# The gates' stage dissolved into the first pair of the mixers, merging's first gate weights rounded in the last pair, and another order of tiles in the second attention

**Profiler page.** How to read it: one execution, slowest core, us unless ns; L and a number is a source line. 1 busy time by engine, 2 the same in 40 slices (tenths; PEclk the granted TensorE clock), 3 DMA queues, 4 the chain that set the end, 5 groups by cost and what they waited for, 6 DMA issues and landing times. The chain is left out here.

```text
span 2068.4 us, 27731 instructions
## 1 busy us (share of the span) xinstructions
PE 1828.9 (88%) x9200; PEld 1461.7 (71%) x9200; DVE 1230.9 (60%) x1982; ACT 998.4 (48%) x1356; POOL 296.9 (14%) x510
## 2 busy tenths in 40 slices
PE   1589999999999999799999899459999999999970
PEld 0368888989898899666666444348787777877760
DVE  4634445435563555455555332468888888888856
ACT  2125445535663465322111132137777777877754
POOL 0210000001110111100000011112222222222104
PEclk9779999997999899899999999669999999999985
DMA  7124112101000001565555511249999999999946
GB/s 277 29 70 178 31 42 62 31 11 32 8 25 11 12 1 32 158 159 150 145 144 133 213 61 61 102 144 379 396 399 399 398 399 398 399 399 399 396 162 244
DMA packets 238253, 366.49 MB, mean 177 GB/s; under 512 B 27329, under 2 KB 125641, under 8 KB 238033
## 3 DMA queue, kind: packets, MB, share of 16 engines
q1 hardware_dynamic: 224722, 315.52, 44.3%
q0 software_dynamic: 7200, 26.22, 3.4%
q10 hardware_dynamic: 6240, 23.60, 2.8%
HBM read 327.53 MB, written 37.78 MB: 177 GB/s over the span
## 5 line engine op out<-in xcount | busy, mean ns | idle before, releaser
L2237 DVE TENSOR_TENSOR w_lo<-room,w_hi 128x2048 fp32r<-128x2048 f32 x102 | 233.2, 2286 | 34.2 <-ACT w_hi L2135 34.2
L837 PE MATMUL at_O<-at_v,at_PT 128*128 128x64 f32 x1632 | 212.1, 276 | 0.0
L2135 ACT ACTIVATE w_hi<-room 128x2048 fp32r<-128x2048 f32 x102 | 195.1, 1913 | 26.6 <-DMA room<-in_w_exp_down_dram 21.1
L837 PEld LDWEIGHTS at_O<-at_v,at_PT 128*128 128x128 f32 x1632 | 206.6, 199 | 0.4
L2237 DVE TENSOR_TENSOR w_lo<-wup,w_hi 128x2048 fp32r<-128x2048 f32 x68 | 155.7, 2293 | 60.2 <-ACT w_hi L2135 60.2
L907 ACT ACTIVATE at_PT<-at_T 128x512 f32<-128x512 f32 (+3 forms) x231 | 110.7, 495 | 161.1 <-PE at_T L812 157.7
L2135 ACT ACTIVATE w_hi<-wup 128x2048 fp32r<-128x2048 f32 x68 | 130.2, 1917 | 106.1 <-DMA wup<-in_w_exp_up_dram 84.8
L1077 DVE CUSTOM_DVE_ANT_0 at_X<-at_S,room 128x128 f32<-128x128 f32 (+3 forms) x192 | 138.7, 723 | 55.4 <-PE at_S L803 53.9
L958 ACT ACTIVATE at_X<-at_X,at_low 128x128 f32<-128x128 f32 (+3 forms) x192 | 143.0, 745 | 15.4 <-DVE at_low L1077 14.3
L732 PE MATMUL at_S<-h_hi,mix_hi 128*128 128x512 f32 x352 | 138.9, 395 | 4.3 <-DVE mix_lo L997 4.3
L812 PE MATMUL at_T<-ident,at_X 128*128 128x128 f32 x848 | 133.6, 283 | 7.0 <-DVE at_v L1027 3.5
(11 more groups left out here) (321 smaller groups left out, 3918.7 us busy)
## 6 DMA issues: line engine op xcount, KB each, us to landing
wup<-in_w_exp_up_dram SPq DMA_DIRECT2D x34, 2048.0 KB, 10.7
room<-in_w_exp_down_dram SPq DMA_DIRECT2D x34, 2048.0 KB, 11.2
wgate<-in_w_exp_gate_dram SPq DMA_DIRECT2D x17, 2048.0 KB, 11.6
room<-in_w_exp_gate_dram SPq DMA_DIRECT2D x17, 2048.0 KB, 11.6
expert_rows<-mod_ffn ACTq DMA_DIRECT2D x34, 512.0 KB, 6.2
mix_raw<-in_w_in_dram SPq DMA_DIRECT2D x32, 512.0 KB, 4.4
mg_wada<-in_w_ada_dram SPq DMA_DIRECT2D x32, 512.0 KB, 4.1
wada<-in_w_ada_dram SPq DMA_DIRECT2D x4, 2048.0 KB, 26.4
```

What stands on the lines that cost most here:

```text
L837: last = pe.matmul(out[:, 0:HD], a.PT[n % 2][:, off:off + P], v[:, 2 * ((u.k0 + off) // P) + b, :], start=(off == 0), stop=(off + P >= u.nk))
L2135: act.activation(w_hi[n][:, part], raw[:, part], ACT.Copy).then_inc(hi_done, 1)
L2237: dve.tensor_tensor(w_lo[n][:, part], raw[:, part], w_hi[n][:, part].bitcast(F32), ALU.subtract).then_inc(lo_done, 1)
```

**Timings so far.**

| | before |
|---|---|
| median of 3 runs (lowest, highest) | 2071.3 us (2070.83, 2074.09) |
| the profiled execution: time / span | 2070.19 / 2068.4 us |
| mean granted TensorE clock, share of full speed | 0.935 |
| busy: PE / DVE / ACT / POOL | 88% / 60% / 48% / 14% |
| gates' stage, first to last instruction | 94.1 to 128.9 us |
| mixers, first projection to last store | 132.9 to 851.6 us |
| merge, first load and first matmul | 854.6 and 863.6 us |

**Computes.**

```python
proj = h @ w_in[l]
q_a, kv_a, gl_a, qkv_b, f_b, mg = jnp.split(proj, IN_SPLITS, axis=-1)
g_a = jax.nn.sigmoid(gl_a).reshape(B, S, NSA_HEADS, 3)
y_a = nsa_attention(...)            # g_a[0]*compressed + g_a[1]*selected + g_a[2]*window
F = jnp.cumsum(jax.nn.log_sigmoid(f_logit.astype(jnp.float32)), axis=1).transpose(0, 2, 1)
...                                 # fox: softmax(q k / 8 + F_query - F_key) @ v
def compress_blocks(kv, pe, w1, w2):
    blocks = kv[:, :, idx] + pe
    hid = jax.nn.gelu(jnp.einsum('bgnld,lde->bgne', blocks, w1))
    return hid @ w2
g_merge_a, g_merge_b = jnp.split(jax.nn.sigmoid(mg), 2, axis=-1)
mixed = (g_merge_a * (y_a @ w_o_nsa[l]) + g_merge_b * (y_b @ w_o_fox[l])) @ w_out[l]
```

**Patch.**

1. The function `gates_and_forget` goes. Its buffers become views of the attention's own tiles, and its steps are called from the mixers: the projection of gates and forget logits ahead of the first pair's items, the transposes of the logits after item 0 (keys), those of the forget logarithms after item 1 (queries), and the 32 matmuls of the compressed branch's positions two at a time between the steps of item 2 (values). The first two items' weights are loaded ahead of `cmp_w1`.
2. Two more items (pair 8) are the first gate weights of merge. They are loaded and split during pair 7. Merge begins with the second column's loads, then the first column's `w_o`, then `ya` and `yb` in halves.
3. The units of an nsa head take the tiles in the order 6, 0, 1, 2, 3, 4, 5, 7.

The diff, cut to its core:

```diff
+NSA_TILES = (6, 0, 1, 2, 3, 4, 5, 7)
...
+        self.items += [Item(8, m) for m in range(2)]
...
-                    self.units += [Unit(pair, h, i, br) for i in TILES for br in (SEL, WIN)]
+                    self.units += [Unit(pair, h, i, br) for i in NSA_TILES for br in (SEL, WIN)]
...
-        for pair in range(7):
+        for pair in range(8):
             halves = [(item, [k]) for item in self.items_of(pair + 1)[:2] for k in PARTS]
...
+    def project_positions(l):
+        if l == 0:
+            pe.wait_ge(m.cmp_step, 2)
+            pe.wait_ge(m.w1_loaded, 32)
+            pe.wait_ge(m.w1_cleared, 2)
+        last = pe.matmul(m.pec_ps, early.w1[:, l, :], m.pe_cols[:, l:l + 1], start=(l == 0), stop=(l == CMP_LEN - 1))
...
     def project(item):
...
+                if item.j == 2:
+                    for l in range(2):
+                        project_positions((half * ND + k) * 2 + l)
...
     def hook(pair):
         for item in plan.items_of(pair):
             project(item)
+            if item.j == 0:
+                turn_logits()
+            if item.j == 1:
+                turn_forget()
...
+    turn_positions()
+    project_small()
     hook(0)
...
+            for item in plan.items[:2]:
+                load(item)
+            for part, x in ((LOW, d["cmp_w1_k"]), (HIGH, d["cmp_w1_v"])):
+                sp.dma_start(early.w1[part, :, part], x[0].rearrange("l d e -> d l e")).then_inc(a.small.w1_loaded, 16)
+            load(plan.items[2])
+            sp.wait_ge(a.small.step, 9)
+            sp.dma_start(fsum_dram, a.small.fT).then_inc(a.small.stored, 16)
+            sp.wait_ge(a.small.stored, 16)
             load_decay(0)
-            load(plan.items[2])
...
-                if pair == 7:
-                    sp.wait_ge(a.w_lo_done, 2 * len(plan.items))
-                    for m in range(2):
-                        sp.dma_start(w.raw[m][:, :, :], d["w_in"][0, :, C_MG + m * D:C_MG + m * D + P]
-                                     .rearrange("(k p) n -> p k n", p=P)).then_inc(w.merge_loaded, 16)
...
 # merge: SP
+            sp.sem_inc(loaded[0], 32)
+            load_merge_weights(sp, d, w_gate[1], w_o[1], 1, loaded[1])
             load_merge_weights(sp, d, None, w_o[0], 0, loaded[0])
-            for y, source in ((yaT, ya_dram), (ybT, yb_dram)):
-                sp.dma_start(y[:, :, :], source.rearrange("(k p) n -> p k n", p=P)).then_inc(y_loaded, 16)
+            for h, half in enumerate(halves):
+                for y, source in ((yaT, ya_dram), (ybT, yb_dram)):
+                    sp.dma_start(y[:, :, half], source.rearrange("(k p) n -> p k n", p=P)[:, :, half]
+                                 ).then_inc(y_loaded[h], 16)
...
 # merge: PE, ahead of a column's gate matmuls; the two waits now stand ahead of its w_o matmuls
-                pe.wait_ge(loaded[s], r * 64 + 64)
...
-                pe.wait_ge(y_loaded, 32)
+                pe.wait_ge(loaded[s], r * 64 + 64)
+                pe.wait_ge(y_loaded[h], 32)
...
 # merge: ACT
-            act.wait_ge(loaded[0], 64)
-            split(0)
+            act.sem_inc(w_hi_done, 1)
...
 # merge: DVE
-            split_w(0, 0)
+            dve.sem_inc(w_lo_done, 1)
```

More of the change, by code:

```diff
@@ L333, in _ @@
                     last.then_inc(turned, 1)
[L338 to L463, removed]
@@ L471 @@
 TILES = tuple(range(NT))
+NSA_TILES = (6, 0, 1, 2, 3, 4, 5, 7)
 PIECES = 4
+NG = 3 * NSA_HEADS
+NS = NG + FOX_HEADS
 PARTS = (slice(0, ND // 2), slice(ND // 2, ND))
@@ L494, in __init__ @@
         grp, q = (pair - 4) // 2, pair - 4
-        if pair < 4:
+        if pair == 8:
+            self.parts = [(slice(0, P), C_MG + kind * D)]
+        elif pair < 4:
             column = {"q": C_QB, "k": C_KB, "v": C_VB}[kind] + pair * P
@@ L648, in wait_for_chunk, with __init__ @@
     eng.wait_ge(a.out[a.plan.owner[c]], a.plan.counts[c])
+class Small:
+    def __init__(self, a, early, sem):
+        self.early, self.w = early, early.w_small
+        self.w_hi, self.w_lo = (q[:, 0:ND * NS].rearrange("p (k n) -> p k n", n=NS) for q in a.q)
+        self.turned_logits, self.zero, self.fT = a.X[3][0:NS, :], a.X[0][0:FOX_HEADS, :], a.X[2][0:FOX_HEADS, :]
+        spare, at = a.PT[1], 0
+        views = []
+        for n in (FOX_HEADS, FOX_HEADS, FOX_HEADS, NG):
+            views.append(spare[:, at:at + NT * n].rearrange("p (t n) -> p t n", n=n))
+            at += NT * n
+        self.f, self.fneg, self.fln, self.gexp = views
+        self.pe_cols, self.valid = spare[:, at:at + CMP_LEN], spare[:, at + CMP_LEN:at + CMP_LEN + 1]
+        self.pe_ps, self.pec_ps = a.O[1][:, 0:CMP_LEN], a.O[1][:, HD:HD + 1]
+        self.logits = a.O[0][:, 0:NT * NS].rearrange("p (t n) -> p t n", n=NS)
+        self.tl = [t[0:NS, :] for t in a.T]
+        self.fps = [t[0:FOX_HEADS, :] for t in a.T]
+        (self.projected, self.copied, self.made, self.multiplied, self.aexp, self.step, self.turned, self.stored,
+         self.cmp_step, self.w1_loaded, self.w1_cleared, self.w_split) = (
+            sem(f"g_{n}") for n in ("projected", "copied", "made", "multiplied", "exp", "step", "turned", "stored",
+                                    "cmp_step", "w1_loaded", "w1_cleared", "w_split"))
 class Mixers:
@@ L692, in __init__ @@
         self.proj = {A: sem("at_proj_a"), V: sem("at_proj_d")}
+        self.small = Small(self, early, sem)
     def values(self, pair):
@@ L722, in mixers_pe, with turn_positions, project_small, turn_logits @@
 def mixers_pe(pe, g, a, h_hi, h_lo):
-    plan, early = a.plan, a.early
+    plan, early, m = a.plan, a.early, a.small
+    def turn_positions():
+        pe.wait_ge(early.small_loaded, 48)
+        pe.wait_ge(early.cmp_loaded, 64)
+        pe.transpose(m.pe_ps, early.pe_rows[:, :], g.ident[0:CMP_LEN, 0:CMP_LEN]).then_inc(m.cmp_step, 1)
+    def project_small():
+        pe.wait_ge(m.w_split, 2)
+        for half in range(2):
+            cols = slice(half * 512, (half + 1) * 512)
+            for k in range(ND):
+                pe.matmul(m.tl[half], m.w_hi[:, k, :], h_hi[:, k, cols], start=(k == 0), stop=False)
+                pe.matmul(m.tl[half], m.w_hi[:, k, :], h_lo[:, k, cols], start=False, stop=False)
+                last = pe.matmul(m.tl[half], m.w_lo[:, k, :], h_hi[:, k, cols], start=False, stop=(k == ND - 1))
+            last.then_inc(m.projected, 1)
+    def turn_logits():
+        pe.wait_ge(m.copied, 2)
+        for i in range(NT):
+            last = pe.transpose(m.logits[:, i, :], m.turned_logits[:, i * P:(i + 1) * P], g.ident[0:NS, 0:NS])
+        last.then_inc(m.multiplied, 1)
+    def turn_forget():
+        pe.wait_ge(m.step, 7)
+        for i in range(NT):
+            last = pe.transpose(m.fps[i // 4][:, (i % 4) * P:(i % 4 + 1) * P], m.fln[:, i, :], g.ident[:, :])
+        last.then_inc(m.turned, 1)
+    def project_positions(l):
[4 more added lines that the diff above has]
+        last = pe.matmul(m.pec_ps, early.w1[:, l, :], m.pe_cols[:, l:l + 1], start=(l == 0), stop=(l == CMP_LEN - 1))
+        if l == CMP_LEN - 1:
+            last.then_inc(m.cmp_step, 1)
     def project(item):
@@ L734, in project @@
                 last = pe.matmul(out[:, cols], lo[:, k, :], h_hi[:, k, cols], start=False, stop=(k == ND - 1))
-            last.then_inc(a.projected, 1)
+                if k == ND - 1:
+                    last.then_inc(a.projected, 1)
+                if item.j == 2:
+                    for l in range(2):
+                        project_positions((half * ND + k) * 2 + l)
     def turn_values(pair, staged):
+        if pair == 0:
+            pe.wait_ge(m.step, 9)
         for half in range(2):
@@ L873, in mixers_act, with split_small, copy_small, exp_small @@
 def mixers_act(act, a):
-    plan = a.plan
+    plan, m = a.plan, a.small
+    def split_small():
+        act.wait_ge(m.early.small_loaded, 48)
+        act.activation(m.w_hi, m.w[:, :, :], ACT.Copy).then_inc(m.w_split, 1)
+        act.wait_ge(m.cmp_step, 1)
+        act.activation(m.pe_cols, m.pe_ps, ACT.Copy).then_inc(m.cmp_step, 1)
+    def copy_small():
+        for half in range(2):
+            act.wait_ge(m.projected, half + 1)
+            act.activation(m.turned_logits[:, half * 512:(half + 1) * 512], m.tl[half], ACT.Copy).then_inc(m.copied, 1)
+    def exp_small():
+        act.wait_ge(m.multiplied, 1)
+        act.activation(m.gexp, m.logits[:, :, 0:NG], ACT.Exp, scale=-1.0).then_inc(m.aexp, 1)
+        act.wait_ge(m.step, 3)
+        act.activation(m.fln, m.fneg, ACT.Exp).then_inc(m.aexp, 1)
+        act.wait_ge(m.aexp, 2)
+        act.activation(m.fln, m.fln, ACT.Ln, bias=1.0).then_inc(m.aexp, 1)
+    def copy_positions():
+        act.wait_ge(m.cmp_step, 3)
+        act.activation(m.early.pec[:, :], m.pec_ps, ACT.Copy).then_inc(m.cmp_step, 1)
     def split(item, parts=PARTS):
@@ L943, in hook @@
             output(item)
+            if item.j == 0:
+                exp_small()
+            if item.j == 2:
+                copy_positions()
```

(60 more changed lines are left out.)

**Estimate beforehand.** TensorE was taken to bound all three places, each with a stretch idle or at half clock. From 2071.3 us: gates -14, merge +3, tiles -7, giving 2053 us, range 2042 to 2063; faster by over 0.2%: 0.90.

**Outcome.** Faster: a run takes 1.0% less time than it did.

The changed kernel took 2052.48 us (median of 4 runs, 2040.27 to 2054.63) against 2071.07 us before (2069.90 to 2074.09): a ratio of 0.9896, 95% interval 0.9855 to 0.9936. The profiled execution had a span of 2049.5 us against 2068.4 us, 18.9 us less, and TensorE's mean granted clock rose from 0.935 to 0.941.

The account below looks back on a forecast made before the run.

Parts of the forecast that it names:

- The gates' gain: From the gates' projection to the first item: items follow at once, giving 10 to 16 us, likeliest 14.
- what comes back: In the gates' stretch: two sets of transposes, about 2.5 us, and position pieces, 7.5 us or 13.65 us at most.
- The lower price named for the pieces: Position pieces between the value matmuls: 0.116 us each, as value-weighing matmuls take at full clock, 7.5 us together.
- Merge's part: Merge's opening: first gate matmul starts near 854.8 instead of 863.6, but a loss of 2 to 5 us, likeliest 3.
- The new wait: Merge's second column: VectorE's split ends near 886.9 against 884.5, TensorE waits some 10 us and restarts at half clock.
- The tiles' order: Openings of the nsa pairs: tile 6's longer scores fill TensorE's wait; clock drop goes at one or two, 7 us.

**Why the prediction was right, and where its steps were off.**

The main cause of the gain is the first part, the gates' stage taken into the first pair. With that part alone the kernel took 2054.75 us against 2069.64, 14.9 of the 18.6 us that the whole change gained; in the traces of the whole change the second pair's projection starts 17.83 us earlier, and no other part of the change lies ahead of it. TensorE had spent 25.1 us from the end of the gates' projection to the first item: 7.2 us on two sets of transposes and the waits for them, 13.65 us on position matmuls at 0.213 us a piece, 4.3 us waiting for the first weights' low part. Now the weights are ready when that projection ends, only 8.9 us of matmuls come back, and the first item starts at full clock (its first seven matmuls had taken 3.0 us, where seven take 1.6 at full clock). These parts are read from the traces; of them only the place of the position matmuls was tried by itself.

The time of the whole was forecast at 2053 us and measured at 2052.48. That the two agree to half a microsecond is luck: three terms made up the forecast, all three were off, and the errors cancelled. By the traces the gates gave 3.8 us more than forecast, merge lost 2.3 us more, and the tiles' order gave 1.3 us less; the four runs themselves lie 14 us apart.

- The gates' gain was put at 14 us (10 to 16) and measured 17.8 in the traces. The mechanism held; the term mis-sized is what comes back. The lower price named for the pieces, 0.116 us, was the right one (0.115), and the transposes cost 1.5 us, not 2.5. With that price the prediction's own terms come to 25.1 - 2.5 - 7.5 + 1.5 = 16.6 us, so its upper end of 16 was set too low, and the measured gain lies outside the range of this term. A likeliest value between that price and the old one of 0.213 us was too careful: between large matmuls at full clock there was no sign of half clock. With the matmuls in one piece the clock fell to half in the midst of them, and the stretch took 3.9 us longer.
- Merge's part was forecast to lose 3 us (2 to 5), since VectorE weighs two pieces of `w_ada` before it makes the second column's low part, and these pieces would now land last. The new wait was forecast at some 10 us and was 10.04; the second column starts 2.4 us later, counted from the mixers' end, as forecast. Its restart at half clock adds 2.8 us (the column takes 20.30 us instead of 17.47), so the trace shows 5.3 us lost against the kernel before. Against kernels in which merge's part alone was put back it is 3.8 us with the tiles in the order 0 to 7 and 3.9 us with the new order; by the medians it is 2.7 us (2057.47 against 2054.75) and 4.9 us (2052.48 against 2047.61), with runs that overlap in both. That `w_ada` is the cause was shown by moving it ahead of the second halves of y: the wait fell from 10.04 to 3.62 us, and the opening of merge, from the end of the mixers' last transposes to its third column, from 56.6 to 49.3 us. The Trainium skill, "TensorE: Matmul & The Clock Gate", section "HAM oscillation — how this bites in real kernels", describes bursts of matmuls that start at the low clock again after each wait for data; the trace agrees: after the 10.04 us the gate matmuls began at 0.50 of full clock.
- The tiles' order was forecast to give 7 us, as the longer scores of tile 6 would fill TensorE's wait at the openings of the nsa pairs and keep the clock up at one or two of them. The stretch of these pairs became 5.7 us shorter, and with the old order alone put back the kernel took 5.0 us more (2057.47 against 2052.48, and no run of the one lies among those of the other). But this step failed in how. The idle did not go: at pair 7's opening 0.48 and 0.80 us became 0.80 and 0.51. In the profiled execution the clock fell at all four openings, and the time at half clock there was 44 us before and 44 us after. What went is the half clock at another place, behind the start of a pair's second head, 10 us in the kernel before and none after. This holds in every trace that was kept. In four with the old order, the time at half clock behind the second heads was 10, 10, 7 and 3 us, and in four with the new order it was none; at the openings it was 44, 44, 51 and 55 us with the old order and 44, 44, 48 and 14 us with the new. Which openings lose how much is not the order's doing: pair 5 kept its full clock before and fell after, but in the three other traces with the old order it fell too. Why the clock fell at the second heads, although in four of these six falls TensorE had no wait of 0.15 us or more there, and why the new order keeps it up there, stays open; no run changes the second heads alone.

**What to carry to other kernels.**

A stage of small dependent steps between two stages that keep TensorE busy is best dissolved: its long engine work goes under the projections, and only its matmuls are paid, at full clock (here 8.9 us in place of 25.1). When work is moved ahead into an earlier stage, look at what the next consumer of the same engine waits for: here the first column started 8 us earlier relative to the mixers' end, and the second column waited 10 us because VectorE's other work came first and its data had been queued behind 2 MB that nobody needed yet. A load's place in the queue is part of the schedule.

**What the runs showed of the hardware.**

The clock at the nsa openings is not fixed by the instructions there. With `w_ada` moved in merge, the nsa pairs execute the same instructions as in the changed kernel, and at pair 5's opening TensorE waits as long (0.79 and 0.51 us, against 0.80 and 0.51), but the clock stayed at full speed there and the nsa stretch took 428.6 us instead of 439.8. Windows of 2 us at pair 5's opening, the changed kernel:

```profile
538.00:540.00 2.00, 1.49 (x14) 1.21 (x12) 0.47 (x4) 1.17 (x4) 0.79 (x4) 1.00 0.00 0
540.00:542.00 2.00, 1.94 (x17) 1.71 (x15) 0.00 (x0) 0.80 (x3) 0.00 (x0) 1.00 0.00 0
542.00:544.00 2.00, 2.00 (x11) 1.59 (x9) 1.38 (x3) 0.00 (x0) 0.00 (x0) 0.50 0.00 0
```

and the kernel with `w_ada` moved:

```profile
535.00:537.00 2.00, 1.49 (x14) 1.28 (x14) 0.93 (x6) 1.65 (x5) 0.97 (x5) 1.00 0.00 0
...
539.00:541.00 2.00, 1.94 (x15) 1.63 (x14) 0.76 (x2) 0.00 (x0) 0.00 (x0) 1.00 0.00 0
541.00:543.00 2.00, 1.45 (x14) 1.41 (x14) 0.81 (x4) 1.25 (x4) 0.40 (x2) 1.00 0.30 119
```

The new order of tiles gave 439.8, 439.8, 441.3 and 428.6 us for this stretch in four traces, the old order 445.5 to 446.5 in four. The time at half clock goes with it: 44, 44, 48 and 14 us with the new order, 55 to 58 us with the old. The changed kernel's one run of 2040.27 us, with a mean clock of 0.953 against 0.941 to 0.948 in its other three, looks like the short kind, as does the 2034.62 us with merge's part undone; that is argued, since neither left a trace. So one profile of this kernel cannot price a change at an opening to better than some 10 us; that needs several.

Idle time of TensorE is not the only thing ahead of a fall of its clock. With the 64 position matmuls of one column in one piece, TensorE was busy 2.00 of 2.00 us in every window of 2 us from 142 to 150 us, and the granted clock still went from 1.00 to 0.50; between matmuls of 512 columns the same pieces ran at 1.00.
